# Norms of the next FFN tiles moved into the up-projections, transposes between down-projection halves, other banks for the last merge outputs

### Which function is being tuned?

```python
def decoder_layer(x, ...):                      # D_MODEL 1024, D_FF 2816
    x = x + 0.5 * rms_norm(swiglu_ffn(rms_norm(x, ffn1_norm_pre), ffn1_w_up, ffn1_w_down), ffn1_norm_post)
    m, nk, nv, nc, ns = parallel_mixers(rms_norm(x, mix_norm_pre), w_in, ...)   # attention, gated delta rule
    x = x + rms_norm(m, mix_norm_post)
    x = x + 0.5 * rms_norm(swiglu_ffn(rms_norm(x, ffn2_norm_pre), ffn2_w_up, ffn2_w_down), ffn2_norm_post)

def swiglu_ffn(x, w_up, w_down):
    gate, up = jnp.split(x @ w_up, 2, axis=-1)
    return (jax.nn.silu(gate) * up) @ w_down

# the mixer ends with
merged = jax.nn.sigmoid(ga) * (oa @ w_branch_a) + jax.nn.sigmoid(gb) * (ob @ w_branch_b)
return merged @ w_out, ...
```

### What does the change do?

Five things. (a) At the start the loads of tiles 0 to 3 are all issued first (tiles 2 and 3 go to `Xr`, whose own first loads wait for the norm), and the weight loads wait for the first two only. (b) In every FFN group the norms of the first two tiles of the next group stand behind up-units 8 and 11; their transposes stand between the two halves of the first down-projection. The norms of the other two stand at the down-projections of the first two tiles, and their transposes between the halves of the second and third; in the single-tile group, both behind the second half. (c) Tile loads for the norm are issued at the group's first slot. (d) `mtr` stands behind unit 12 of the mixer's plan instead of unit 6. (e) The last four outputs of the merge use banks 6, 2, 4, 6 instead of 6, 4, 6, 4, tiles 2 and 3 of the second FFN are transposed after the second of them, and the first up-units wait for the bank that they write.

```diff
@@ -25,6 +25,8 @@
 MIX_GROUPS = [[0, 1, 2, 3], [4, 5, 6, 7], [8, 9, 10, 11], [12, 13, 14, 15], [16]]
 MERGE_GROUPS = [[0, 1, 2, 3], [16], [4, 5, 6, 7], [8, 9, 10, 11], [12, 13, 14, 15]]
 SAMPLE = 16
+
+NORM_AT = (8, 11)
 DOWN_PARTS = [(0, 6), (6, 12), (12, 17), (17, 22)]
 FM_PARTS = [(0, 5), (5, 9), (9, 17), (17, 21)]
 FFN_SEQ = [t for g in FFN_GROUPS for t in g]
@@ -363,13 +365,18 @@
     return [v for _, _, v in sorted(out, key=lambda y: y[:2])]
 
 
-def next_tiles(groups, gi, i):
+def next_tiles(groups, gi):
 
     if gi + 1 >= len(groups):
         return []
-    n, m = len(groups[gi]), len(groups[gi + 1])
-    base = sum(len(g) for g in groups[:gi + 1])
-    return [base + j for j in range(m) if j * n // m == i]
+    base = first(groups, gi + 1)
+    return list(range(base, base + len(groups[gi + 1])))
+
+
+def normed_in(groups, gi, i):
+
+    rest = next_tiles(groups, gi)[2:]
+    return rest if len(groups[gi]) == 1 else rest[i:i + 1]
 
 
 def first(groups, gi):
@@ -409,7 +416,7 @@
 def mixer_plan():
 
     plan = proj_units(0)
-    plan.insert(6, ('mtr',))
+    plan.insert(12, ('mtr',))
     parts = {}
     for gi in range(1, 5):
         u = proj_units(gi)
@@ -472,14 +479,16 @@
     pe_transpose(q, k, 'm', n, bankno, k.hbm[:, :])
 
 
-def pe_norm_transposes(q, k, w, places):
+def pe_norm_transposes(q, k, w, some, group):
+
     S = k.sig
-    for j, n in enumerate(places):
+    for n in some:
+        j = group.index(n)
         q.wait_ge(*S['hb'].at(w, n))
         if j == 0 and n > 0:
             q.wait_ge(*S['hT'].at(w, n - 1))
         if j >= 2:
-            q.wait_ge(*S['hT'].at(w, places[j - 2]))
+            q.wait_ge(*S['hT'].at(w, n - 2))
         pe_transpose(q, k, w, n, j % 2, k.hb[:, n % 2, :])
 
 
@@ -502,8 +511,8 @@
                 q.wait_ge(*S['hT'].at('m', n0 - 2))
             elif i == 2 and gi > 0 and len(FFN_GROUPS[gi - 1]) > 1:
                 q.wait_ge(*S['post'].at(w, n0 - 1))
-            elif i == 2 and w == 2 and gi == 0:
-                q.wait_ge(*S['post'].at(1, 16))
+            elif i in (1, 2) and w == 2 and gi == 0:
+                q.wait_ge(*S['post'].at(1, 13 + i))
             b = (i % 3) * 2
             for c in range(8):
                 x = e.matmul(bank(k, b, T), lhsT=k.wup[:, j, 0, c, :], rhs=k.hT[:, c, 0:T], start=(c == 0), stop=(c == 7))
@@ -520,8 +529,11 @@
             b = 6 if i % 2 == 0 else 4
             if i >= 2:
                 q.wait_ge(*S['post'].at(w, n - 2))
+            elif i == 0 and w == 2 and gi == 0:
+                q.wait_ge(*S['post'].at(1, 16))
             elif i == 0 and w == 0 and gi > 0:
                 q.wait_ge(*S['hT'].at('m', n - 1))
+            nxt = next_tiles(FFN_GROUPS, gi)
             for hh in range(2):
                 for j in range(22):
                     if gi == 0 and i == 0 and hh == 0 and j in (0, 6, 12, 17):
@@ -529,7 +541,12 @@
                     x = e.matmul(bank(k, b + hh), lhsT=k.actT[:, j, i * 128:(i + 1) * 128], rhs=k.wdn[:, j, hh * 512:(hh + 1) * 512],
                                  start=(j == 0), stop=(j == 21))
                 x.then_inc(*S['out_mm'].by(w, n, hh))
-            pe_norm_transposes(q, k, w, next_tiles(FFN_GROUPS, gi, i))
+                if hh == 0 and i == 0:
+                    pe_norm_transposes(q, k, w, nxt[:2], nxt)
+                elif hh == 0:
+                    pe_norm_transposes(q, k, w, normed_in(FFN_GROUPS, gi, i - 1), nxt)
+            if nt == 1:
+                pe_norm_transposes(q, k, w, normed_in(FFN_GROUPS, gi, 0), nxt)
             if w == 0 and i >= 1:
                 if i >= 2:
                     q.wait_ge(*S['hT'].at('m', n - 2))
@@ -959,11 +976,15 @@
             if gi > 0 and c8 % 2 == 1 and c8 // 2 < len(MERGE_GROUPS[gi - 1]):
                 pe_output(q, k, gi - 1, c8 // 2, 6)
     q.wait_ge(*S['mm'].at(78))
-    pe_norm_transposes(q, k, 2, [0, 1])
-    pe_output(q, k, 4, 0, 6)
-    pe_norm_transposes(q, k, 2, [2, 3])
-    for i in range(1, 4):
-        pe_output(q, k, 4, i, 6 if i % 2 == 0 else 4)
+    pe_norm_transposes(q, k, 2, [0, 1], [0, 1, 2, 3])
+    for i in range(4):
+        pe_output(q, k, 4, i, LAST_OUT[i])
+        if i == 1:
+            pe_norm_transposes(q, k, 2, [2, 3], [0, 1, 2, 3])
+
+
+
+LAST_OUT = (6, 2, 4, 6)
 
 
 def pe_output(q, k, gi, i, b):
@@ -971,11 +992,12 @@
     n = first(MERGE_GROUPS, gi) + i
     q.wait_ge(*S['wo_in'].at())
     q.wait_ge(*S['mT'].at(gi, 7))
-    if gi < 4 or i < 2:
-        if n > 0:
-            q.wait_ge(*S['post'].at(1, n - 1) if gi < 4 or i == 0 else S['mm'].at(79))
-    else:
-        q.wait_ge(*S['post'].at(1, n - 2))
+    if gi == 4 and i in (1, 2):
+        q.wait_ge(*S['mm'].at(79))
+    elif gi == 4 and i == 3:
+        q.wait_ge(*S['post'].at(1, n - 3))
+    elif n > 0:
+        q.wait_ge(*S['post'].at(1, n - 1))
     for hh in range(2):
         for c in range(8):
             x = e.matmul(bank(k, b + hh), lhsT=k.mT[gi % 2][:, c, i * 128:(i + 1) * 128], rhs=k.wo[:, c, hh * 512:(hh + 1) * 512],
@@ -988,7 +1010,7 @@
     S = k.sig
     q.wait_ge(*S['cb_in'].at())
     q.wait_ge(*S['const_in'].at('last'))
-    pe_norm_transposes(q, k, 0, [0, 1, 2, 3])
+    pe_norm_transposes(q, k, 0, [0, 1, 2, 3], [0, 1, 2, 3])
     pe_ffn(q, k, 0)
     pe_mixer(q, k)
     pe_merge(q, k)
@@ -1001,9 +1023,9 @@
 def act_norm(q, k, w, n):
     e, S = q.e, k.sig
     s = n % 2
-    q.wait_ge(*S['Xn_in%d' % s].at(w, n))
+    q.wait_ge(*norm_loaded(k, w, n))
     q.wait_ge(*S['sq'].so_far())
-    e.activation(out=k.sqj[:, :], in_=k.Xn[:, s, :], func=AF.Square, accum_out=k.ssq[:, s:s + 1]).then_inc(*S['sq'].by(w, n))
+    e.activation(out=k.sqj[:, :], in_=norm_source(k, w, n)[:, s, :], func=AF.Square, accum_out=k.ssq[:, s:s + 1]).then_inc(*S['sq'].by(w, n))
     q.wait_ge(*S['sq'].at(w, n))
     if n >= 2:
         q.wait_ge(*S['hb'].at(w, n - 2))
@@ -1048,8 +1070,10 @@
             e.activation(out=k.sg[i % 2][:, 0:T], in_=bank(k, (i % 3) * 2, T), func=AF.Silu).then_inc(*S['sg'].by(w, gi, i))
             if w == 0 and gi > 0 and i == 1:
                 act_mixer_norm(q, k, n0 - 1)
+            if i in (NORM_AT[0], NORM_AT[1]) and NORM_AT.index(i) < len(next_tiles(FFN_GROUPS, gi)):
+                act_norm(q, k, w, next_tiles(FFN_GROUPS, gi)[NORM_AT.index(i)])
         for i in range(nt):
-            for m in next_tiles(FFN_GROUPS, gi, i):
+            for m in normed_in(FFN_GROUPS, gi, i):
                 act_norm(q, k, w, m)
             if w == 0 and i >= 1:
                 act_mixer_norm(q, k, n0 + i - 1)
@@ -1232,10 +1256,10 @@
                 act_post(q, k, 1, first(MERGE_GROUPS, gi - 1) + c8 // 2, 6)
             if gi == 4 and c8 in (4, 6):
                 act_norm(q, k, 2, c8 // 2 - 2)
-    act_norm(q, k, 2, 2)
-    act_norm(q, k, 2, 3)
     for i in range(4):
-        act_post(q, k, 1, first(MERGE_GROUPS, 4) + i, 6 if i % 2 == 0 else 4)
+        if i < 2:
+            act_norm(q, k, 2, 2 + i)
+        act_post(q, k, 1, first(MERGE_GROUPS, 4) + i, LAST_OUT[i])
 
 
 def act_program(e, k):
@@ -1283,7 +1307,7 @@
     q.wait_ge(*S['recip'].at(w, n))
     if n >= 2:
         q.wait_ge(*S['tr'].at(w, n - 2))
-    e.tensor_scalar(out=k.hb[:, s, :], in0=k.Xn[:, s, :], scalar1=k.rstd[:, s:s + 1], scalar2=None,
+    e.tensor_scalar(out=k.hb[:, s, :], in0=norm_source(k, w, n)[:, s, :], scalar1=k.rstd[:, s:s + 1], scalar2=None,
                     op0=ALU.mult).then_inc(*S['hb'].by(w, n))
 
 
@@ -1346,19 +1371,20 @@
                 dve_mixer_hb(q, k, n0 - 1)
             if w == 0 and gi > 0 and i == 6:
                 dve_mixer_evict(q, k, n0 - 1, 6)
+            if i in (NORM_AT[0] + 1, NORM_AT[1] + 1) and NORM_AT.index(i - 1) < len(nxt):
+                dve_hb(q, k, w, nxt[NORM_AT.index(i - 1)])
         for i in range(nt):
             n = n0 + i
-            new = next_tiles(FFN_GROUPS, gi, i)
-            m0 = first(FFN_GROUPS, gi + 1)
-            for m in new[:2]:
+            for m in nxt[:2] if i == 0 else normed_in(FFN_GROUPS, gi, i - 1):
+                dve_evict(q, k, w, m, nxt.index(m), nxt.index(m) % 2)
+            for m in normed_in(FFN_GROUPS, gi, i):
                 dve_hb(q, k, w, m)
+            if nt == 1:
+                for m in normed_in(FFN_GROUPS, gi, 0):
+                    dve_evict(q, k, w, m, nxt.index(m), nxt.index(m) % 2)
             if w == 0 and i >= 1:
                 dve_mixer_hb(q, k, n - 1)
             dve_post(q, k, w, n, 6 if i % 2 == 0 else 4)
-            for x, m in enumerate(new):
-                dve_evict(q, k, w, m, m - m0, x % 2)
-                if x + 2 < len(new):
-                    dve_hb(q, k, w, new[x + 2])
             if w == 0 and i >= 1:
                 dve_mixer_evict(q, k, n - 1, 2)
 
@@ -1611,12 +1637,13 @@
                 dve_hb(q, k, 2, (c8 - 5) // 2)
     for m in range(2):
         dve_evict(q, k, 2, m, m, m)
-        dve_hb(q, k, 2, m + 2)
-    dve_post(q, k, 1, 13, 6)
-    for m in range(2, 4):
-        dve_evict(q, k, 2, m, m, m % 2)
```

(59 more changed lines are left out.)

### Where does the old version spend its time?

How to read it: one execution, slowest core, us unless ns; L and a number is a source line. 1 busy time by engine, 2 the same in 40 slices (tenths; PEclk the granted TensorE clock), 3 DMA queues, 4 the chain that set the end, 5 groups by cost and what they waited for, 6 DMA issues and landing times.

```text
span 2243.5 us, 38291 instructions; the slowest of 8 cores (2216.8 to 2243.5 us)
## 1 busy us (share of the span) xinstructions
PE 1912.2 (85%) x14255; PEld 1056.0 (47%) x14255; DVE 787.9 (35%) x1413; ACT 765.7 (34%) x1564; POOL 402.5 (18%) x460
## 2 busy tenths in 40 slices
PE   4979978999868888788898873879987999989998
PEld 2434453444425556555567752344433444544443
DVE  2123223142244564564645542322333132232311
ACT  1122233131255455456555530243452221222211
POOL 1010000010112212212232234222332010100101
PEclk9989988999979899899998875889998999989999
DMA  8942042035200000000013075741377520220201
GB/s 155 193 111 71 10 116 85 10 102 125 82 24 23 6 7 30 6 7 15 7 25 24 12 128 153 169 134 43 132 177 162 122 94 1 76 76 1 94 1 57
DMA packets 66012, 160.55 MB, mean 72 GB/s; under 512 B 15395, under 2 KB 33315, under 8 KB 60806
## 3 DMA queue, kind: packets, MB, share of 16 engines
q1 hardware_dynamic: 48886, 107.12, 14.8%
q0 software_dynamic: 16944, 50.97, 13.6%
HBM read 168.37 MB, written 42.65 MB: 94 GB/s over the span
## 4 chain that ended last, share of the span: by engine, by line
PE 70%; DVE 8%; issue 7%; ACT 6%; DMA 5%; POOL 2%; another core or an unknown queue 1%; DVEq 0%; SPq 0%; ACTq 0%; POOLq 0%
PE ps L509 15%; PE ps L512 14%; PE ps L529 13%; PE ps L948 5%; PE ps L598 5%; PE ps L955 2%; PE ps L981 2%; DVE acc L1405 2%; PE ps L757 2%; ACT P L1197 1%; DVE nmax L1538 1%; PE ps L787 1%; PE ps L762 1%; DMA Xn<-x_p 1%; DMA Xr<-x_p 1%
## 5 line engine op out<-in xcount | busy, mean ns | idle before, releaser
L509 PE MATMUL ps<-hT,wup 128*128 128x512 bf16 (+1 forms) x1760 | 372.9, 357 | 32.6 <-DVE hT L1293 20.2
L512 PE MATMUL ps<-hT,wup 128*128 128x512 bf16 (+1 forms) x1760 | 366.3, 352 | 0.0
L529 PE MATMUL ps<-wdn,actT 128*128 128x512 bf16 x1496 | 330.7, 381 | 24.8 <-DMA wdn<-w_down 14.7
L1343 DVE TENSOR_TENSOR actT<-ps,sg 128x512 bf16<-128x512 f32 (+1 forms) x220 | 134.3, 612 | 538.0 <-PE ps L512 498.6
L1684 POOL TENSOR_TENSOR Xr<-Xr,tmp 128x1024 f32<-128x1024 f32 x51 | 119.5, 2344 | 1081.0 <-DVE tmp L1330 1039.4
L1048 ACT ACTIVATE sg<-ps 128x512 bf16<-128x512 f32 (+1 forms) x220 | 117.1, 533 | 501.8 <-PE ps L509 482.0
L509 PEld LDWEIGHTS ps<-hT,wup 128*128 128x128 bf16 x1760 | 163.0, 100 | 204.3 <-issue 44.9
L512 PEld LDWEIGHTS ps<-hT,wup 128*128 128x128 bf16 x1760 | 163.0, 100 | 171.6 <-issue 9.7
L529 PEld LDWEIGHTS ps<-wdn,actT 128*128 128x128 bf16 x1496 | 145.3, 98 | 201.6 <-issue 33.8
L598 PE MATMUL ps<-hB,wfm 128*128 128x512 bf16 (+1 forms) x840 | 188.5, 374 | 14.5 <-ACT acc L1095 5.8
L948 PE MATMUL ps<-hC,wgate 128*128 128x512 bf16 (+1 forms) x640 | 134.9, 355 | 18.6 <-DVE sga L1605 9.4
(11 more groups left out here) (256 smaller groups left out, 2464.0 us busy)
## 6 DMA issues: line engine op xcount, KB each, us to landing
wup<-w_up POOLq DMA_DIRECT2D x22, 1024.0 KB, 17.9
x_d<-Xr SPq DMA_DIRECT2D x34, 512.0 KB, 3.9
Xr<-x_d SPq DMA_DIRECT2D x34, 512.0 KB, 3.6
Xn<-x_d SPq DMA_DIRECT2D x17, 512.0 KB, 5.0
Xn<-x_p SPq DMA_DIRECT2D x16, 512.0 KB, 6.3
Xr<-x_p SPq DMA_DIRECT2D x16, 512.0 KB, 4.3
y_p<-Xr SPq DMA_DIRECT2D x16, 512.0 KB, 2.7
wdn<-w_down POOLq DMA_DIRECT2D x4, 1536.0 KB, 47.7
```

The lines of the kernel that those rows point to most:

```text
L509: x = e.matmul(bank(k, b, T), lhsT=k.wup[:, j, 0, c, :], rhs=k.hT[:, c, 0:T], start=(c == 0), stop=(c == 7))
L512: x = e.matmul(bank(k, b + 1, T), lhsT=k.wup[:, j, 1, c, :], rhs=k.hT[:, c, 0:T], start=(c == 0), stop=(c == 7))
L529: x = e.matmul(bank(k, b + hh), lhsT=k.actT[:, j, i * 128:(i + 1) * 128], rhs=k.wdn[:, j, hh * 512:(hh + 1) * 512], start=(j == 0), stop=( ...
L1343: e.tensor_tensor(out=k.actT[:, j, 0:T], in0=bank(k, (i % 3) * 2 + 1, T), in1=k.sg[i % 2][:, 0:T], op=ALU.mult).then_inc(*S['actT'].by(w, ...
```

### How long did it take before?

| | us |
|---|---|
| median of 3 runs | 2236.1 (2231.96 to 2238.93) |
| the profiled execution, its own time | 2245.01 |
| its span, slowest core | 2243.5 |
| spans of the 8 cores | 2216.8 to 2243.5 |
| TensorE busy | 1912.2 (85%) |
| VectorE, ScalarE, GpSimd busy | 787.9, 765.7, 402.5 |
| mean granted TensorE clock, this core | 0.920 |

### What was expected?

The prediction took TensorE to bound both FFNs and the merge's end, with idle time at the seams to win. Its terms, 2 + 7 + 5 + 7 + 11 + 14 = 46 us, gave 2190; with a little given back, 2192 us, range 2174 to 2212.

### What happened to the run time?

New time over old: 0.9909, so faster.

| | before | after |
|---|---|---|
| median, us | 2238.57 (5 runs) | 2220.03 (5 runs) |
| profiled execution, its own time, us | 2245.01 | 2220.03 |
| span of the slowest core, us | 2243.5 (core 1) | 2218.5 (core 5) |
| mean of the 8 cores' spans, us | 2229.0 | 2208.0 |
| TensorE, VectorE, ScalarE busy, us | 1912.2, 787.9, 765.7 | 1898.5, 777.5, 801.3 |

The ratio is 0.9909, 95% interval 0.9892 to 0.9925: about 20 us faster, where 46 were counted. One of the five executions of each kernel ran in a slower state of the chip (2429.8 and 2365.2 us); the ratio leaves them out. ScalarE is 36 us busier, which is 28 more table loads of 1.28 us; its norms need them, nearly all now that they stand between the up-units.

A forecast was written before the change was run, and what follows sets the result against it.

The forecast's parts named there:

- the merge's end: Last merge outputs: third up-unit freed from the output's bank, 7.45 us, faster first matmul group, some transpose waits: 11 us.
- The start: Start of the first FFN: two pauses in the stream close, two more tile loads enter it; 2 us won.
- The full-group seams of the first FFN: Between full groups: waits for hT, 8.9 us in three, go; a later wait for hbm swallows part; 7 us won.
- the seam behind the single tile: First FFN: hb's 8.0 us wait goes, against two norms stalling some 2.5 us each; 5 us net at most.
- The wait for the mixer's norm: First FFN: 12.1 us wait for hbm hangs on the last output's chain and swallows what is saved ahead.
- The mixer transpose six units later: Mixer: moving the transpose back hides the other long hbm wait, 8 us less a rest; 7 us won.
- The transposes' waits: Merge's end: a little of these waits was to be won, as part of the 11 us there.
- The rest of the second FFN: Second FFN: waits for hT, 9.8 us, and hb, 8.5 us, go, less stalls in the single group; 14 us won.
- The forecast's way to end slower: All groups: norms with table loads stall up-projections, late tile loads push weights back; 2256 us, chance of slower 0.03.

### Why was the prediction wrong?

It had the direction, and it named most of the seams, but the time of 2192 us (range 2174 to 2212) missed the measured 2220 us.

**The step that failed: the sum for the merge's end had no term for the load that the moved norm waits for.** The prediction took the norms of the next tiles for work of ScalarE with table loads of 1.28 us, and priced them only where the up-units are short, 2.5 us each. That tile loads and weights share the DMA it counted in one direction only, as tile loads that push the weights back; it never asked when the tile is there. In the second FFN's first group the norm behind unit 8 stood 27.7 us for its tile, because 512 KB had to share the DMA engines with up-weights and down-weights: 31 us from issue to landing. ScalarE works in order, the Silu of the next unit stood behind the norm, and TensorE lost 22.0 us, plus a slow start (3.57 us instead of 1.89 for the first 8 matmuls). The stretch from the merge's last output to that FFN's first down-projection grew by 19.4 us, where the prediction took a wait of 7.45 us out of it; with the last outputs of the merge, 17.1 us were lost where 11 were to be won. With those two norms behind units 18 and 20 instead, the kernel took 2197.4 us (ratio to before 0.9807, against 0.9909); with the norms left in place and the weights issued behind the tiles, 2195.8 us (0.9796). Either edit alone gives back 23 to 24 us, and brings the time to within 6 us of the forecast.

That near hit is partly luck, since the other terms were off in both directions, as told below. In the kernel before the two tiles' loads took 23.8 and 34.4 us, as slow as after, but they were issued as follows and the first of their norms came at 1785.10 us, with the down-projection, so nobody waited:

```profile
1728.57 0.76 SPq L2004 DMA_DIRECT2D Xn<-x_d  x1
...
1731.57 0.50 SPq L2004 DMA_DIRECT2D Xn<-x_d  x1
```

The Trainium skill, "DMA: Bandwidth & Descriptors", section "Issuing engines are not separate DMA queues", says that transfers issued from different engines all run on the same 16 DMA engines and interleave there. The runs agree: SyncE's 512 KB took 31 us beside GpSimd's weights, and two such tiles took 7.3 us with the weights held back.

**The start, 2 us counted: right in kind.** The prediction said that an earlier first matmul would only wait longer for weights. The first up-projection began 4.3 us earlier (mean of the cores), and the last wait for down-weights ended at 129.0 to 130.1 us on the five cores that still had a long one, where it had ended at 129.8 to 135.0 us on the eight before (132.4 in the mean): some 3 us. Here too a norm waited for its tile, 15.3 us of ScalarE, and the first group's up-projection grew by 11.0 us; but that was no loss. With those norms moved behind units 18 and 20 the 11 us went, and 14 us came back behind them, 11 of them in waits for down-weights; the kernel took 2217.1 us against 2220.0, with an interval that covers no change.

**The full-group seams of the first FFN and the seam behind the single tile, 7 + 5 us counted.** The mechanism held, but the sum did not follow from its own terms: 8.0 us less two stalls of 2.5 us are 3, not 5, and 1.5 of the 8.9 us of waits for hT that were put to the full-group seams stood behind the single tile. The two norms inside the single tile's short up-projection stall TensorE by 2.0 and 1.9 us in the first FFN (core 1), near the 2.5 us each that was put against them, and the 8.0 us wait for hb is gone. The wait for the mixer's norm in the single tile's group stayed: 12.1 us before and 8.6 after on core 1, 7.7 and 12.5 on core 5. That it hangs on the last output's chain, as the prediction said, fits, but no run isolates it. With the start, the first FFN became 17.2 us shorter, where 14 were counted.

**The mixer transpose six units later, 7 us counted: too much.** The mixer as a whole became 3.9 us shorter. On core 1 the wait fell from 7.50 to 4.32 us, and three waits of 0.9 to 1.0 us appeared ahead of it.

**The merge's end, 11 us counted: half of it, once the stall is taken out.** With the first group's norms late the last outputs and the first group together took 5.6 us less than before (120.1 to 114.5 us). The other bank did free the third up-unit. But the 7.45 us were those of core 1; on the 8 cores that wait was 0 to 8.9 us, 5.2 in the mean. Nor had it been a matter of banks alone. VectorE stood 11.1 us in the last output's post-norm, waiting for GpSimd's addition, and that one for a residual tile to be loaded; GpSimd and VectorE before, core 1:

```profile
1711.03 2.33 POOL L1684 TENSOR_TENSOR Xr<-Xr,tmp 128x1024 f32<-128x1024 f32 x1 [11.12 <-DMA Xr<-x_d]
...
1713.46 1.41 DVE L1330 SCALAR_TENSOR_TENSOR tmp<-ps,r,gpost 128x512 f32<-128x512 f32 x2 [11.07 <-POOL Xr L1684]
```

Now the up-units meet the same chain through VectorE's order, as a wait at the fourth unit, 4.1 us at most and 2.6 in the mean. The transposes' waits gave little: 7.6 us for hb and 3.5 for hT before, 10.4 for hb after.

**The rest of the second FFN, 14 us counted: 18.0 measured.** The waits for hT and hb went from 18.3 us to 2.2, and the stalls in the single group were 2.5 us in all, not 5. The rest is TensorE's pace: the first 8 matmuls behind three of those waits had taken 3.38, 3.57 and 2.65 us, the one group left behind such a wait takes 1.89, and TensorE's busy time in this stretch fell by 5.3 us for the same work, from 423.4 us at a granted clock of 0.98 to 418.1 at 1.00.

The forecast's way to end slower, norms that stall the up-projections of all groups, was close to what happened, but named the wrong reason. The norms' own work stalls nothing in a full group: with the weights held back, both norms ran behind units 8 and 11, table loads included, and no up-unit waited for them.

### What carries over to other kernels?

Before an instruction is moved ahead on an engine that works in order, ask when its input lands, and not only how long the instruction takes; whatever stands behind it in the queue pays for the difference. A load that was slow at no cost becomes a stall as soon as its reader moves up, and it is slowest just where the weights stream. Put the reader behind the stream or the stream behind the small load; both gave back 23 to 24 us here. And a stall ahead of a stage that waits for its weights anyway costs nothing: repair the one on the path.

### What did the runs show of the hardware?

- A 512 KB tile took 3.2 us from issue to landing when the weight loads had ended (issued at 1743.8 us in the kernel after; from 1746 to 1750 us the DMA share was 0.14), and 24 to 37 us when it was issued within 5 us behind some 5 MB (in bf16) of casting weight loads of another queue.
- After the 22.0 us in which TensorE did nothing, the granted clock of that stretch was 0.56 of full speed, which is near the lower of its two levels, 1.2 of 2.4 GHz; the first 8 matmuls behind it took 3.57 us, and later groups take 1.89. The Trainium skill, "TensorE: Matmul & The Clock Gate", section "Part 1: The HAM clock gate (the "warmup" mystery)", says that the default state is the throttled one and that activity releases it; the trace agrees, with 0.94 in the 39 us of matmuls behind the pause.
- Moving TensorE's pauses out did not cost clock: the cores' means were 0.920 to 0.927 before, 0.930 to 0.935 with the norms late in the second FFN and 0.931 to 0.936 with the weights held back, though TensorE worked a slightly larger share of the span (85% before, 86% with the weights held back).
